# A third PSUM bank, rounded slot weights, and weight units placed outside the ring in an expert stage

**Profile.** One profiled execution on the slowest core, in us unless ns is written; L12 is line 12 of the kernel. 1 busy time (PEld: TensorE's weight loads), 2 busy tenths in 40 slices (PEclk: granted clock), 3 DMA queues, 4 the chain that ended last, 5 costly groups with the idle time before them and its releaser, 6 DMA issues.

```text
span 2276.2 us, 34624 instructions
## 1 busy us (share of the span) xinstructions
PE 2228.0 (98%) x14218; PEld 1704.3 (75%) x14218; DVE 1042.0 (46%) x1311; ACT 703.4 (31%) x782; POOL 49.1 (2%) x56
## 2 busy tenths in 40 slices
PE   8999999999999999999999999999999999999997
PEld 7888888888888888888888666666666666666663
DVE  5444559986575666666663322222122111221224
ACT  4334443334444444444424111111111111111112
POOL 0000000000000000000100000000000000000000
PEclk9999999999999999999999999999999999999999
DMA  8555455555355555555755899999999999999994
GB/s 262 187 181 185 148 171 177 185 170 185 113 186 182 185 185 186 186 186 182 256 194 222 338 421 422 422 422 419 417 418 413 414 415 413 410 416 415 418 410 187
DMA packets 250666, 643.37 MB, mean 283 GB/s; under 512 B 5173, under 2 KB 185397, under 8 KB 198378
## 3 DMA queue, kind: packets, MB, share of 16 engines
q1 hardware_dynamic: 249578, 635.61, 73.2%
q0 software_dynamic: 880, 6.32, 0.7%
q10 hardware_dynamic: 144, 0.52, 0.1%
HBM read 640.34 MB, written 2.10 MB: 282 GB/s over the span
## 4 chain that ended last, share of the span: by engine, by line
PE 94%; DVE 3%; DMA 1%; ACT 1%; issue 1%; DVEq 0%; SPq 0%; ACTq 0%
PE ps_proj L1494 22%; PE ps_proj L1711 20%; PE ps_proj L1495 11%; PE ps_s L1744 10%; PE ps_t L1664 6%; PE ps_t L1762 6%; PE ps_s L1485 4%; PE ps_s L1487 2%; PE ps_t L1468 2%; PE ps_s L1468 2%; PE ps_proj L1623 1%; DMA raw<-in_w_out_dram 1%; PE ps_t L1469 1%; PE ps_s L1469 1%; PE ps_t L1528 1%
## 5 line engine op out<-in xcount | busy, mean ns | idle before, releaser
L1494 PE MATMUL ps_proj<-x_both,w_both 128*128 128x512 f32 x2144 | 758.8, 399 | 0.0
L1495 PE MATMUL ps_proj<-x_both,w_both 128*128 128x256 f32 x2144 | 601.8, 281 | 0.0
L921 DVE TENSOR_TENSOR w_both<-raw,w_both 128x2048 fp32r<-128x2048 f32 x196 | 472.3, 2410 | 210.3 <-ACT w_both L640 209.9
L1494 PEld LDWEIGHTS ps_proj<-x_both,w_both 128*128 128x128 f32 x2144 | 402.7, 188 | 99.1
L1711 PE MATMUL ps_proj<-ring,xt 128*64 128x256 f32 x4224 | 461.5, 379 | 0.0
L1711 PEld LDWEIGHTS ps_proj<-ring,xt 128*64 128x64 f32 x4224 | 305.1, 137 | 164.9 <-issue 19.0
L1495 PEld LDWEIGHTS ps_proj<-x_both,w_both 128*128 128x128 f32 x2144 | 405.0, 189 | 0.1
L640 ACT ACTIVATE w_both<-raw 128x2048 fp32r<-128x2048 f32 x196 | 373.7, 1910 | 90.6 <-PE ps_proj L1495 44.6
L1744 PE MATMUL ps_s<-ring,ht 128*64 128x512 f32 x1056 | 233.9, 595 | 0.1
L1269 DVE SCALAR_TENSOR_TENSOR hidden<-ps_proj,slot_w,gate_sig 128x256 f32<-128x256 f32 x33 | 16.0, 484 | 354.8 <-ACT gate_sig L802 344.0
L1277 DVE TENSOR_TENSOR y_lo<-ps_s,y_hi 128x1024 fp32r<-128x1024 f32 x64 | 75.4, 1219 | 222.1 <-ACT y_hi L820 222.1
(11 more groups left out here) (279 smaller groups left out, 2040.8 us busy)
## 6 DMA issues: line engine op xcount, KB each, us to landing
raw<-in_w_in_dram SPq DMA_DIRECT2D x79, 2048.0 KB, 8.5
ring<-in_w_gate_dram SPq DMA_DIRECT2D x64, 2048.0 KB, 12.7
ring<-in_w_up_dram SPq DMA_DIRECT2D x64, 2048.0 KB, 15.9
ring<-in_w_down_dram SPq DMA_DIRECT2D x64, 2048.0 KB, 9.7
raw<-in_w_branch_dram SPq DMA_DIRECT2D x12, 2048.0 KB, 7.9
raw<-in_w_out_dram SPq DMA_DIRECT2D x8, 2048.0 KB, 8.2
ring<-in_w_gate_dram SPq DMA_DIRECT2D x4, 1024.0 KB, 11.0
ring<-in_w_up_dram SPq DMA_DIRECT2D x4, 1024.0 KB, 14.3
```

The lines of the kernel that those rows point to most:

```text
L921: nc.vector.tensor_tensor(split_lo(u, w), raw_half(u, w), split_hi(u, w).bitcast(F32), ALU.subtract).then_inc(s_lo, 1)
L1494: pe.matmul(sums[:, :], hi[:, t, :], x_both[:, :, t, :], start=(t == 0), stop=False)
L1495: ins = pe.matmul(sums[:, 0:TOK], lo[:, t, :], x_hi[:, t, :], start=False, stop=(t == KT - 1))
```

**Timings so far.**

| what | before |
|---|---|
| median of 3 runs (lowest to highest) | 2267.52 us (2263.24 to 2269.39) |
| the profiled execution, its span | 2277.95 us, 2276.2 us |
| TensorE busy, weight loads busy | 2228.0 us (98%), 1704.3 us (75%) |
| VectorE, ScalarE busy | 1042.0 us (46%), 703.4 us (31%) |
| mean granted clock of TensorE | 0.997 |
| chain that ended last, by engine | PE 94%, DVE 3%, DMA 1%, ACT 1%, issue 1% |
| gate and up products of the experts, 128x256, x4224 | 461.5 us, 379 ns each |
| down products of the experts, 128x512, x1056 | 233.9 us, 595 ns each |
| experts' gather, two groups of x544 | 112.8 and 109.0 us |
| combine, two groups of x256 | 106.9 and 100.8 us |

**Computes.**

```python
x = layer_norm(alpha * x + token_mixer(x, ...), ln1_g, ln1_b)
idx, w = route(x, router_w, router_bias)      # top 8 of 64 experts, from 4 of 8 groups; weights scaled
y[t] = sum over e in idx[t] of w[t, e] * ((silu(x[t] @ w_gate[e]) * (x[t] @ w_up[e])) @ w_down[e])
shared = (silu(x @ ws_gate) * (x @ ws_up)) @ ws_down
x = layer_norm(alpha * x + y + shared, ln2_g, ln2_b)
```

**Modification.** A third bank, `ps_proj[0]` or `ps_proj[1]`, whichever is idle, takes turns with `swing[1]` in gathers and combines; transposes and slot weights of a quad use `swing[0]`. A quad's routing weights are stored rounded, with the remainder beside them, so that the slot weights are formed by fp32r products and the two parts are added afterwards. The rows of the first LayerNorm are loaded six units later. The shared down matrix and the first gate unit of the experts have SBUF places of their own, so two more ring slots hold expert units from the start. The diff, cut:

```diff
-        sh_ht = at("sh_ht", [P, FT, TOK], F32, 140)
-        sh_hidden = [at(f"sh_hidden{r}", [P, F], F32, 142 + r) for r in range(2)]
+        sh_ht = at("sh_ht", [P, FT, TOK], F32, 198.5)
+        sh_hidden = [at(f"sh_hidden{r}", [P, F], F32, 203.5 + r) for r in range(2)]
+        sh_down = at("sh_down", [P, FT, D], F32, 128)
+        first_gate = at("first_gate", [P, 2, 2048], F32, 176)
-        quad_w = at("quad_w", [P, TT, 4], F32, 197.25)
+        quad_w = at("quad_w", [P, TT, 2, 4], F32R, 197.25)
+        first_banks = [swing[(t if t < 4 else t + 1) % 2] for t in range(8)]
+        quad_banks = [swing[1], ps_proj[0][:, :]] * 4
+        rows_banks = [swing[1], ps_proj[1][:, :]] * 4
+        job_banks = swing * 4
...
-        N_SHARED = 3
+        N_SHARED = 1
...
             sp.wait_ge(s_mm, units)
-            sp.dma_start(ring[2][:, :, :], sh_down_v[0]).then_inc(s_w[2], 16)
...
                     for j in range(6):
+                        if is_first_gate(p, j):
+                            continue
...
+                        if isinstance(n, int) and n == RING - 1:
+                            sp.wait_ge(s_shifted[1], 1)
+                            sp.dma_start(sh_down[:, :, :], sh_down_v[0]).then_inc(s_shdown, 16)
+                        if isinstance(n, int) and n == RING:
+                            sp.wait_ge(s_hlo, 2)
+                            sp.dma_start(first_gate[:, :, :], pair_source(0, bass.ds(0, 2)).rearrange("e p m -> p e m")
+                                         ).then_inc(s_first_gate, 16)
...
             pool.wait_ge(s_mlo, 4)
+            pool.wait_ge(s_mm, BASE_OUT + 6)
             pool.dma_start(ln_g[:, :], ln1_g.to_broadcast([P, D])).then_inc(s_lnp, 16)
...
-                nc.vector.tensor_copy(quad_w[:, :, :], weight[:, :, bass.ds(4 * q, 4)]).then_inc(s_select, 1)
+                dve.wait_ge(s_select, 4 * q + 1)
+                nc.vector.tensor_tensor(quad_w[:, :, 1, :], w, quad_w[:, :, 0, :].bitcast(F32), ALU.subtract
+                                        ).then_inc(s_select, 1)
...
+                        parts = bank[rows, 8 * k:8 * k + 8].rearrange("p (h e) -> p e h", h=2)
+                        nc.vector.tensor_reduce(slot_w[rows, k:k + 1], parts[:, 2 * k + a, :], AX_X, ALU.add
+                                                ).then_inc(s_slotw, 1)
...
-                        ins = pe.matmul(swing[1][:, 4 * k:4 * k + 4], select[:, tt, k * P:(k + 1) * P].bitcast(F32),
-                                        quad_w[:, tt, :], start=(tt == 0), stop=(tt == TT - 1))
+                        ins = pe.matmul(bank[:, 8 * k:8 * k + 8], select[:, tt, k * P:(k + 1) * P],
+                                        quad_w[:, tt, :, :], start=(tt == 0), stop=(tt == TT - 1))
...
                 if not is_first(q):
...
-                    combine(8 * (q - 1), 0, 2)
-                    pe.wait_ge(s_acc, 8 * (q - 1) + 3)
+                    combine(8 * (q - 1), 0, 2, rows_banks)
+                if is_first(q):
+                    turn_selects(swing[1])
                 turn_hidden(p)
                 if not is_first(q):
-                    pe.wait_ge(s_acc, 8 * (q - 1) + 4)
+                    combine(8 * (q - 1), 1, 2, rows_banks)
                     pe.wait_ge(s_ht, p + 1)
-                    combine(8 * (q - 1), 1, 2)
-                    pe.wait_ge(s_acc, 8 * (q - 1) + 7)
-                for k in range(2):
-                    for tt in range(TT):
-                        ins = turn_select(k, tt)
-                ins.then_inc(s_spread, 1)
+                    turn_selects(swing[0])
...
-                gather_part(q + 1, 0)
-                pe.wait_ge(s_xt, 8 * (q + 1) + 3)
+                gather_part(q + 1, 0, 4, quad_banks)
+                pe.wait_ge(s_spreadt, q + 1)
                 turn_hidden(p)
-                pe.wait_ge(s_xt, 8 * (q + 1) + 4)
-                gather_part(q + 1, 4, 1)
+                gather_part(q + 1, 4, 4, quad_banks)
                 pe.wait_ge(s_ht, p + 1)
-                gather_part(q + 1, 5, 3)
-                slot_weights(q + 1)
+                slot_weights(swing[0])
```

More of the change, by code:

```diff
@@ L177, in build @@
         job_first = at("job_first", [P, MAX_JOBS], I32, 197.125)
-        quad_w = at("quad_w", [P, TT, 4], F32, 197.25)
-        slot_w = at("slot_w", [P, 2], F32, 197.28125)
+        quad_w = at("quad_w", [P, TT, 2, 4], F32R, 197.25)
+        slot_w = at("slot_w", [P, 2], F32, 197.3125)
         top_in_group = at("top_in_group", [P, TT, N_ROUTE_GROUPS, 8], F32, 197.5)
@@ L251, in build @@
         s_jobw = [sem(f"s_jobw{r}") for r in range(RING)]
+        s_shdown, s_first_gate = map(sem, ("s_shdown", "s_first_gate"))
         s_unit, s_select, s_gathered, s_xt, s_wmm, s_slotw, s_sig, s_hidden, s_hturned, s_ht = map(sem, (
@@ L409, in unit_loads, with is_first_gate @@
             return p + (N_SHARED + j) // RING + 1
+        def is_first_gate(p, j):
+            return isinstance(p, int) and p == 0 and j == 0
         def quads(eng, body):
@@ L788, in _, with take_gathered @@
             round_rows(1)
-            def take_gathered(q, first):
+            def take_gathered(q, first, banks):
                 for t in range(first, first + 4):
                     act.wait_ge(s_gathered, 8 * q + t + 1)
-                    nc.scalar.activation(xt[:, 2 * t:2 * t + 2, :].rearrange("p a c -> p (a c)"), swing[gather_swing(t)],
+                    nc.scalar.activation(xt[:, 2 * t:2 * t + 2, :].rearrange("p a c -> p (a c)"), banks[t],
                                          ACT.Copy).then_inc(s_xt, 1)
@@ L812, in take_spread @@
                 act.wait_ge(s_spread, n + 1)
-                nc.scalar.activation(spread_t[:, :, :], swing[1].rearrange("p (k c) -> p k c", k=2),
+                nc.scalar.activation(spread_t[:, :, :], swing[int(is_first(n))].rearrange("p (k c) -> p k c", k=2),
                                      ACT.Copy).then_inc(s_spreadt, 1)
@@ L825, in _ @@
                 nc.scalar.activation(sh_hidden[tt][:, :], ps_proj[tt][:, 0:F], ACT.Silu).then_inc(s_shsig, 1)
-            take_gathered(0, 0)
+            take_gathered(0, 0, first_banks)
             act.wait_ge(s_shturn, 1)
             nc.scalar.activation(sh_ht[:, :, :], swing[0].rearrange("p (f c) -> p f c", f=FT), ACT.Copy).then_inc(s_shht, 1)
-            take_gathered(0, 4)
+            take_gathered(0, 4, first_banks)
             def quad(q):
                 silu(2 * q, 0)
+                if is_first(q):
+                    take_spread(q)
                 take_hidden(2 * q)
-                take_spread(q)
+                if not is_first(q):
+                    take_spread(q)
                 take_rows(2 * q, 0)
                 silu(2 * q + 1, 1)
-                take_gathered(q + 1, 0)
+                take_gathered(q + 1, 0, quad_banks)
                 take_hidden(2 * q + 1)
-                take_gathered(q + 1, 4)
+                take_gathered(q + 1, 4, quad_banks)
                 take_rows(2 * q + 1, 1)
@@ L844, in _, with job_spread @@
             n_jobs = job_count(act)
-            def job_spread(i):
+            def job_spread(i, bank):
                 act.wait_ge(s_spread, QUADS + i + 1)
-                nc.scalar.activation(spread_t[:, 0, :], swing[1][:, 0:TOK], ACT.Copy).then_inc(s_spreadt, 1)
+                nc.scalar.activation(spread_t[:, 0, :], bank[:, 0:TOK], ACT.Copy).then_inc(s_spreadt, 1)
             silu(PAIRS, 0)
             take_hidden(PAIRS)
-            job_spread(0)
+            job_spread(0, swing[0])
             for c in range(4):
@@ L866, in one_job @@
                                          ACT.Copy).then_inc(s_xt, 1)
-                job_spread(i)
+                job_spread(i, swing[1])
                 silu(PAIRS + i, 0)
@@ L1247, in select_quad @@
                     dve.wait_ge(s_spread, q)
+                w = weight[:, :, bass.ds(4 * q, 4)]
+                nc.vector.tensor_copy(quad_w[:, :, 0, :], w).then_inc(s_select, 1)
                 for tt in range(TT):
@@ L1252, in select_quad, with weights_of_slots @@
                                             ALU.is_equal).then_inc(s_select, 1)
-                nc.vector.tensor_copy(quad_w[:, :, :], weight[:, :, bass.ds(4 * q, 4)]).then_inc(s_select, 1)
-            def weights_of_slots(q):
+                dve.wait_ge(s_select, 4 * q + 1)
+                nc.vector.tensor_tensor(quad_w[:, :, 1, :], w, quad_w[:, :, 0, :].bitcast(F32), ALU.subtract
+                                        ).then_inc(s_select, 1)
+            def weights_of_slots(q, bank):
                 dve.wait_ge(s_wmm, q + 1)
@@ L1278, in take_rows, with add_up @@
                                             ALU.subtract).then_inc(s_ylo, 1)
-            def add_up(n, tt):
+            def add_up(n, tt, banks):
                 for c in range(4):
@@ L1285, in add_up @@
                     cols = acc[:, tt, c * 512:(c + 1) * 512]
```

(119 more changed lines are left out.)

4 lines of the change are left out of this document (removed).

**Predicted.** TensorE was taken to pace the expert stage, with the weight stream close behind. Terms of 15 x 0.56 + 16 x (0.47 + 0.4) = 22 us, plus 1 us or so ahead, led to 2246 us, between 2239 and 2260 us.

**Effect.** New time over old: 0.9859, so faster.

| what | before | after |
|---|---|---|
| median (lowest to highest, runs) | 2267.92 us (2263.24 to 2269.39, 4) | 2235.07 us (2233.44 to 2236.46, 4) |
| ratio, 95% interval | | 0.9859 [0.9844, 0.9875] |
| span of the profiled execution | 2276.2 us | 2233.9 us |
| TensorE busy | 2228.0 us (98%) | 2198.7 us (98%) |
| chain that ended last, by engine | PE 94%, DMA 1% | PE 78%, DMA 20% |

The kernel is 32.85 us faster, 1.4%. Forecast were 2246 us and a range of 2239 to 2260 us: the direction was right, the gain that was forecast too small.

The account below looks back on a forecast made before the run.

Parts of the forecast that it names:

- The waits for a bank: Expert stage: TensorE's waits for one PSUM bank, 0.56 + 0.47 = 1.03 us a quad, should both go.
- The slot weights: Expert gathers: eight fp32 passes in 0.79 us become four matmuls on rounded operands, 0.4 us less.
- The stream as the next limit: Expert stage: a quad's weights take 59.6 us, TensorE wants 59.3 us; lag 0.3 us a quad, some 5 us.
- a lead of 10 us from the two new places: Before the experts: two more units land early, 10 us at this rate, expected to cover the lag nearly.
- The rival: Late expert stage: 410 GB/s is the memory's limit, a quad takes 61.4 us, kernel 2278 us; no chance of its own.
- The stretch ahead of the experts: Later LayerNorm rows and first gathers: worth 1 us or so, since TensorE hardly idles there.

Follow-up runs that it names:

- the lighter stream: Changed kernel with half of every sixth unit left out (the second down unit of each pair loads one of its two experts): 2226.45 us.

**Why the prediction was right in direction and too small in size.**

The main cause of the gain is that TensorE no longer waits for a PSUM bank in the expert stage. From the first pair to the last this stage fell from 964.8 to 939.7 us. With the third bank and the rounded slot weights alone it was 944.6 us, with the two new places in SBUF alone 964.7 us, as before. Of the 2.17 us that TensorE saves in a quad, 1.71 us are the bank waits and 0.46 us the slot weights; the trace tells them apart, no run does. Of two profiled executions that ran the long stretch of the mixer before the experts alike, that of before spanned 2267.4 us and that of after 2237.1 us: 25.3 of these 30.3 us lie in the expert stage, 3.6 us between the mixer's last projection and the first gather, 0.5 us from there to the first pair, 2.2 us in the mixer, and 1.2 us are lost at the end, where TensorE now waits 1.3 us for the last pair's weights.

The terms of the forecast came to 22 us in the stage and 1 us ahead of it, 9.9 us less than the medians show. Of these, 3.3 us lie in the stage and 3.1 us ahead of it, 1.2 us go off at the end, and 4.6 us belong to no part of the change. Without the last the kernel would have taken some 2239.7 us, at the fast edge of the range.

- **The waits for a bank were priced too low; this is the step that failed.** The forecast took them from the list of waits, 0.56 us a combine and 0.47 us a gather, 1.03 us a quad. From start to start in the chain they cost 0.97 and 0.74 us, 1.71 us a quad: a gather with its transposes went from 8.79 to 8.05 us, a combine from 9.50 to 8.53 us. The list counts idle time only behind the modelled end of the product ahead, here the two transposes of hidden at 0.38 us in a gather. Where nothing stopped it, TensorE started the next product 0.13 us after them, not 0.38; with the wait it was 0.85 us, so that the wait cost 0.72 us where the list had 0.47. In a combine it was 0.14 us and 1.01 us, a cost of 0.87 us. Together that is 1.59 of the 1.71 us. The Trainium skill states (Perfetto Trace Analysis, Tensor Engine Instruction) that the profiler estimates the end of a matmul from its size. The next product's start 0.13 us after transposes of 0.38 us agrees.
- **The slot weights were sized well.** Estimated were 0.4 us less a quad; it was 0.46 us, from 0.80 to 0.34 us.
- **The stream as the next limit was foreseen, its lag was not.** The forecast had TensorE asking for a quad in 59.3 us against 59.6 us for the stream, 5 us of lag in all, nearly covered by a lead of 10 us from the two new places. TensorE asked for one in 58.58 us, the stream gave one in 59.65 us (25.17 MB at 422 GB/s), and the lag of 1.07 us a quad used up the lead in the eighth of the quads. With half of one unit in six left out, every quad took 58.6 us and the stage 930.9 us: the whole saving on TensorE is 964.8 - 930.9 = 33.9 us, and the stream takes back 8.8 us of it. Without the two new places the lead lasted four quads, with them seven. They brought the later weights 3.3 us earlier, not 10: both units landed before the experts began, but then every place was full, and the stream stood still until 7.2 us after the first pair's start, where without them it went on 0.1 us after it.
- **The two errors nearly cancel in the stage**: the waits gave 0.68 us a quad more than forecast, 10 to 11 us in all, and the stream took 8.8 us back. 22 us were forecast, 25.1 us came.
- **The rival fell.** It held that the 410 GB/s seen late before was all that the memory could give. After the change the rate was 422 GB/s from 1400 to 2100 us. The lower figure was what TensorE asked for: 25.17 MB in a quad of 60.74 us is 414 GB/s, and before it was 415 GB/s from 1900 to 2100 us; the 410 GB/s were read over 100 us, which is no whole number of quads. For one core's stream the Trainium skill (DMA: Bandwidth & Descriptors, Measured) has 425 GB/s in its largest transfer, issued from GpSimd; the 422 GB/s here agree.
- **The stretch ahead of the experts was worth more than the 1 us given to it.** There the broadcast loads of the LayerNorm rows ran beside the loads of the last projection's weights: one of these took 16.5 us from issue to landing in before, 9.6 us after. With all of the change but the later rows, TensorE's idle time between 1110 and 1160 us was 2.4 us, with them none, and the way from that projection to the first gather went from 133.0 to 129.6 us; over five executions with the rows early it was 131.4 to 133.2 us. The prediction had TensorE hardly idle there, where it idled 2.5 us before. That the granted clock can be at its lower level, 1.2 GHz, for some 3 us after the wait (0.97 in the mean of these 50 us), as in two of these five, was not counted.
- **Some 4.6 us of the medians' difference belong to no part of the change that an experiment isolated.** The stretches that changed account for 25.3 + 3.6 + 0.5 - 1.2 = 28.2 us, the medians differ by 32.85 us. The two profiles above have 2.2 us of the rest in the mixer, where the same products run at one of two paces, 353.3 or 346.7 ns for a 512-column and a 256-column product. The same program before showed both, and its executions lay between 2262.7 and 2279.7 us; eight executions of the changed one lay between 2233.4 and 2238.9 us. The fastest of each differ by 29.3 us, near the 28.2 us that the stretches give. That the changed kernel's executions reach up to 2250 us was expected of four more of them, and it fell; but seven of before, measured beside these four, lay between 2265.2 and 2270.1 us, without a late one either. So it is open whether the change makes the fast pace more likely or these were fast draws.

**What to carry to other kernels.**

Price a wait of TensorE from start to start, against a place where the same products run undisturbed, and not by the idle time in the list of waits: here 1.71 us a quad stood where the list had 1.03. When an engine that paces a stage gets faster, compute what it then asks of the stream from the whole saving, and count in how many rounds the lead is used up; buffers outside the ring buy rounds, and only when the engine outruns the stream. Count such a lead by when the later weights land: here two units of 10 us brought them 3.3 us forward, since the stream stood still with every place full. A DMA rate that equals bytes over the engine's own period may be demand and not a limit, even at a DMA share of 1.0, as the 414 GB/s here were.

**What was not expected of the hardware.**

A run of alternating fp32r products (512 and 256 columns, a weight load for each) holds one of two paces for hundreds of microseconds, 346.7 or 353.3 ns a pair, at a granted clock of 1.00. The large changes of pace came where the run was interrupted, by a wait or by other products between: in the first profile of before 346.7 ns turned to 353.3 ns at 654 us, behind 16 products of another kind. Over the mixer this was worth 10.6 us between two executions of one kernel: 1095.8 and 1106.4 us for before up to its last projection. By the gap that the Trainium skill gives between matmuls that follow each other, with no budget for a weight load (TensorE: Matmul & The Clock Gate, Back-to-back issue gap: columns at 2.4 GHz and about 2.5 ns), a pair would take an estimated 325 ns; both paces here are longer. What draws the pace was not settled.

DMA share is not a measure of how near the stream is to its limit: it read 1.00 to 1.01 at 410 to 415 GB/s before as well as at 422 GB/s after, and 0.99 at 395 GB/s with the lighter stream.
